# The first norm and modulation of a decoder layer: other load order, root in two parts, operand rows in halves, second unit as catch-up

### What does this kernel compute?

```python
c_act = jax.nn.silu(c)                                   # c: 1 prompt row, 8 sample rows
mod = (c_act @ w_ada[l] + b_ada[l])[:, None, :]          # w_ada: 1024 x 6144
sh1, sc1, g1, sh2, sc2, g2 = jnp.split(mod, N_MOD, axis=-1)
h = rmsnorm(x, norm1_g[l]) * (1 + sc1) + sh1             # x: 1024 prompt rows, 8 sample rows, width 1024
y, ... = mixer(h, ...)                                   # z = h @ w_in, 17 column blocks of 128, then heads
x = x + g1 * y
h = rmsnorm(x, norm2_g[l]) * (1 + sc2) + sh2
x = x + g2 * (jnp.square(jax.nn.relu(h @ w_ff1[l])) @ w_ff2[l])
return rmsnorm(x, final_g), ...
```

### Which lines change?

The loads go x0 to x3, the small vectors, w_ada column 0, x4 to x7, w_in of unit 0, w_ada columns 1 to 3, w_in of unit 1, columns 4 to 7 (before: all of x, vectors, columns 0 and 1, w_in of unit 0, ...); four of the later w_ada loads now come after w_in of unit 2. The root is taken by ScalarE from the sums directly, rows 0 to 5 first, then 6, 7 and the sample rows; the diagonals follow it. Transposes, copies and column 0 are ordered to match. The operand rows of each block (VectorE, ScalarE, VectorE) are made in two halves of 512. Unit 0 takes each block as it comes, with the columns one block ahead; unit 1 follows from block 3 on (`SECOND_AT`). ScalarE makes the high part of unit 0's weights after the spread copies, and that of unit 1's after block 2. The w_ada multiplications between units start after unit 2, no longer after unit 1, and their turning is one or two units later, through a buffer of its own. Core of the diff:

```diff
     for i in range(KD):
         chunk(("x", i), "V")
-    chunk("states", "V")
+        if i == 4:
+            chunk("states", "V")
...
-ADA_AFTER = {1: 4, 2: 4, 3: 3, 4: 3, 5: 2}
-COLS_AHEAD = 3
+ADA_AFTER = {2: 4, 3: 4, 4: 3, 5: 3, 6: 2}
+SECOND_AT = {3: (0,), 4: (1, 2), 5: (3, 4), 6: (5,), 7: (6,), 8: (7,)}
...
+        mod_later = span(YAB_AT + 4096, 512)
...
-            for i in range(KD):
+            def load_x(i):
                 sp.dma_start(xrow[:, i, :], x_prompt[0, i * P:(i + 1) * P, :]).then_inc(x_loaded[i], 16)
+            for i in range(4):
+                load_x(i)
...
             load_ada(0)
+            for i in range(4, KD):
+                load_x(i)
+            load_w(0)
             load_ada(1)
-            load_w(0)
             load_ada(2)
             load_ada(3)
             load_w(1)
-            for q in range(4, KD + ADA_SLOTS):
+            for q in range(4, KD):
                 load_ada(q)
-            q = KD + ADA_SLOTS
+            q = KD
...
-                if k == LAG:
+                if k == 3:
...
+            def row_root(cols):
+                act.wait_ge(sumsq_ready, sums)
+                return nc.scalar.activation(rstd[:, cols], sumsq[:, cols], ACT.Sqrt, bias=eps[:], scale=1.0 / D)
...
+                for half in range(2):
+                    cols = slice(512 * half, 512 * half + 512)
+                    act.wait_ge(hpre_ready, 2 * k + half + 1)
+                    nc.scalar.activation(hhi[:, k, cols], wk[1 + k % 2][:, cols], ACT.Identity,
+                                         bias=modT[:, k, 0:1]).then_inc(hhi_ready, 1)
...
+            act.wait_ge(const_ready, 7)
+            act.wait_ge(c_loaded, 32)
+            nc.scalar.activation(csig[:], crow[:], ACT.Sigmoid).then_inc(csig_ready, 1)
+            act.wait_ge(xs_loaded, 16)
+            row_sum(KD, slice(0, S), xsrow[:])
+            for i in range(5):
+                x_sum(i)
+            copy_states()
             cols_to_rows(0)
-            high_of(0)
-            spread_copy(1, CHUNK_AT["norm1"], 0)
+            x_sum(5)
+            row_root(slice(0, 6)).then_inc(first_root, 1)
             act.wait_ge(tps_read, 3)
             cols_bias(0)
-            spread_copy(1, CHUNK_AT["norm1"], 1)
-            spread_copy(1, CHUNK_AT["norm1"], 2)
+            x_sum(6)
+            x_sum(7)
+            row_root(slice(6, R)).then_inc(root_ready, 1)
+            for t in range(NT):
+                spread_copy(1, CHUNK_AT["norm1"], t)
+            high_of(0)
             cols_to_rows(1)
             for k in range(KD):
+                h_high(k)
                 if k + 1 < KD:
                     cols_bias(k + 1)
-                h_high(k)
                 if k + 2 < KD:
                     cols_to_rows(k + 2)
-                if k == 1:
+                if k == 2:
                     high_of(1)
...
+            copy_x(0)
+            copy_x(1)
+            dve.wait_ge(csig_ready, 1)
+            nc.vector.tensor_tensor(csig[:], crow[:], csig[:], ALU.mult).then_inc(c_ready, 1)
+            copy_x(2)
+            copy_x(3)
+            dve.wait_ge(tps_full, 1)
+            nc.vector.tensor_copy(cT[:], tps[:, 192:448].rearrange("p (k r) -> p k r", k=KD)).then_inc(tps_read, 1)
+            nc.vector.tensor_copy(vecT[:], tps[:, 0:84]).then_inc(tps_read, 1)
+            nc.vector.tensor_copy(tapT[:], tps[:, 84:84 + CK * CONV_C]).then_inc(tps_read, 1)
+            copy_x(4)
+            copy_states()
+            copy_x(5)
+            dve.wait_ge(first_root, 1)
+            link(nc.vector.reciprocal(rstd[:, 0:6], rstd[:, 0:6]))
+            diagonal(wk[1], 0, 3)
+            diagonal(wk[1], 3, 6)
+            cols_gain(0)
+            copy_x(6)
+            copy_x(7)
+            dve.wait_ge(root_ready, 1)
+            link(nc.vector.reciprocal(rstd[:, 6:R], rstd[:, 6:R]))
+            sample_diagonal(wk[1])
+            diagonal(wk[1], 6, KD)
+            dve.wait_ge(rstd_ready, NT)
             for k in range(KD):
-                cols_gain(k)
-                if k == 0:
-                    dve.wait_ge(rstd_ready, NT)
+                if k:
+                    cols_gain(k)
                 h_pre(k)
-                if k:
-                    h_low(k - 1)
-            h_low(KD - 1)
+                h_low(k)
...
+                    if c == 1:
+                        mod_to_rows(1)
                     if c == 2:
-                        mod_to_rows(2)
+                        mod_finish(1)
                     convolve(TAPS["ga"][c])
...
+            def cols_step(k, j, out):
+                if k == 0 and j:
+                    low_made(pe, j)
+                for w, x in ((whi, hhi), (wlo, hhi), (whi, hlo)):
+                    if k == 0 and j == 0 and w is wlo:
+                        low_made(pe, 0)
+                    for t in range(NT):
+                        if j == 0 and w is whi:
+                            pe.wait_ge(hhi_ready if x is hhi else hlo_ready, 2 * k + 1 + (t > 0))
+                            if t == NT - 1:
+                                pe.wait_ge(h_sample_ready, k + 1)
+                        last = nc.tensor.matmul(out[:, t, 0:TW], w[:, j, k, :], x[:, k, t * TW:(t + 1) * TW],
+                                                start=(k == 0 and w is whi and x is hhi),
+                                                stop=(k == KD - 1 and x is hlo))
+                if k == KD - 1:
+                    last.then_inc(psum_full, 1)
...
+            pe.wait_ge(const_ready, 3)
+            for i in range(4):
+                turn_x(i)
+            turn_vectors()
+            turn_x(4)
+            turn_states()
+            pe.wait_ge(quarters_ready, 1)
+            pe.wait_ge(tps_read, 3)
+            modulate_cols(0)
+            turn_x(5)
+            transpose_cols(0)
+            turn_x(6)
+            turn_x(7)
+            for t in range(NT):
+                spread(1, CHUNK_AT["norm1"], t)
+            modulate_cols(1)
...
                 if u == 0:
-                    pe.wait_ge(quarters_ready, 1)
-                    pe.wait_ge(tps_read, 3)
-                    modulate_cols(0)
-                    spread(1, CHUNK_AT["norm1"], 0)
-                    transpose_cols(0)
-                    spread(1, CHUNK_AT["norm1"], 1)
-                    spread(1, CHUNK_AT["norm1"], 2)
-                    modulate_cols(1)
                     freed(n - 2)
                     freed(n - 1)
-                    products_of_two(0, [chunk_of(n), chunk_of(n + 1)], COLS_AHEAD, cols_and_sample)
+                    for k in range(KD + 1):
+                        if k + 1 < KD:
+                            transpose_cols(k + 1)
+                        if k < KD:
+                            cols_step(k, 0, chunk_of(n))
+                        if k + 2 < KD:
+                            modulate_cols(k + 2)
+                        for later in SECOND_AT.get(k, ()):
+                            cols_step(later, 1, chunk_of(n + 1))
```

More of the change, by code:

```diff
@@ L280, in decoder_trunk @@
         vecT = sb("vecT", [P, 84])
+        eps = sb("eps", [P, 1])
         tapT = span(7 * N + PAD, CK * CONV_C)
@@ L458, in decoder_trunk @@
         root_ready = sem("root_ready")
+        first_root = sem("first_root")
         diag_ready = sem("diag_ready")
@@ L796, in _ @@
             const(nc.gpsimd.memset(sumsq[:], 1.0))
+            const(nc.gpsimd.memset(eps[:], EPS))
             for w in work:
@@ L1363, in _, with copy_x @@
                                     ).then_inc(quarters_ready, 1)
-            for i in range(KD):
+            def copy_x(i):
                 n = CHUNK_AT[("x", i)]
-                if i == 4:
-                    dve.wait_ge(csig_ready, 1)
-                    nc.vector.tensor_tensor(csig[:], crow[:], csig[:], ALU.mult).then_inc(c_ready, 1)
                 dve.wait_ge(psum_full, n + 1)
@@ L1435, in h_pre @@
             def h_pre(k):
[L1437 to L1440, removed]
-            def h_low(k):
[L1444 to L1448, removed]
+                for half in range(2):
+                    cols = slice(512 * half, 512 * half + 512)
+                    if k >= 2:
+                        dve.wait_ge(hlo_ready, 2 * (k - 2) + half + 1)
+                    nc.vector.scalar_tensor_tensor(wk[1 + k % 2][:, cols], xT[:, k, cols], A1[:, k, 0:1],
+                                                   wk[0][:, cols], ALU.mult, ALU.mult).then_inc(hpre_ready, 1)
+            def h_low(k):
+                for half in range(2):
+                    cols = slice(512 * half, 512 * half + 512)
+                    dve.wait_ge(hpre_ready, 2 * k + half + 1)
+                    dve.wait_ge(hhi_ready, 2 * k + half + 1)
+                    nc.vector.scalar_tensor_tensor(hlo[:, k, cols], wk[1 + k % 2][:, cols],
+                                                   modT[:, k, 0:1], hhi[:, k, cols].bitcast(F32),
+                                                   ALU.add, ALU.subtract).then_inc(hlo_ready, 1)
```

(47 more changed lines are left out.)

111 lines of the change are left out of this document (39 added, 72 removed).

### What did one profiled run look like?

One profiled execution on the slowest core, in us unless ns is written; L12 is line 12 of the kernel. 1 busy time (PEld: TensorE's weight loads), 2 busy tenths in 40 slices (PEclk: granted clock), 3 DMA queues, 4 the chain that ended last, 5 costly groups with the idle time before them and its releaser, 6 DMA issues.

```text
span 1068.5 us, 19321 instructions
## 1 busy us (share of the span) xinstructions
PE 1035.0 (97%) x7843; PEld 1004.8 (94%) x7843; DVE 830.1 (78%) x1213; ACT 434.6 (41%) x637; POOL 226.6 (21%) x225
## 2 busy tenths in 40 slices
PE   6899999999999899999999999999999999999996
PEld 5687899999999798999999999999999999999996
DVE  5687799885466987877677677789988988988866
ACT  6531122221334556555555554574342442442221
POOL 3720000000102100000000000044554554554500
PEclk8899999999989889999999999999999999999999
DMA  9979734433336522734544444487545445326212
GB/s 283 338 233 365 215 71 99 98 74 79 85 68 176 138 80 70 220 111 151 158 134 151 132 159 131 151 270 232 170 132 180 132 130 176 106 81 218 79 55 106
DMA packets 118243, 161.21 MB, mean 151 GB/s; under 512 B 6946, under 2 KB 80105, under 8 KB 116090
## 3 DMA queue, kind: packets, MB, share of 16 engines
q1 hardware_dynamic: 112263, 146.25, 43.1%
q0 software_dynamic: 5808, 13.17, 6.8%
q10 hardware_dynamic: 82, 0.55, 0.2%
HBM read 110.40 MB, written 37.44 MB: 138 GB/s over the span
## 4 chain that ended last, share of the span: by engine, by line
PE 84%; DVE 8%; DMA 2%; issue 2%; SPq 2%; ACT 1%; DVEq 0%; ACTq 0%
PE banks L2415 27%; PE banks L2530 24%; PE banks L2183 22%; PE banks L2570 3%; PE banks L2203 2%; DMA plain<-in_w_ada 1%; SPq L602 1%; PE banks L2214 1%; PE banks L2300 1%; DVE split L1977 1%; DMA plain<-in_w_in 1%; PE banks L2602 1%; PE banks L2278 1%; DVE split L1719 1%; DVE xT L2021 0%
## 5 line engine op out<-in xcount | busy, mean ns | idle before, releaser
L2415 PE MATMUL banks<-split 128*128 128x262 f32 x2688 | 333.6, 286 | 4.4 <-DVE gate_s L1565 2.9
L2415 PEld LDWEIGHTS banks<-split 128*128 128x128 f32 x2688 | 330.8, 191 | 7.0 <-DVE gate_s L1565 3.5
L2530 PE MATMUL banks<-split 128*128 128x258 f32 x2352 | 283.2, 283 | 3.3 <-DVE xT L2021 1.6
L2530 PEld LDWEIGHTS banks<-split 128*128 128x128 f32 x2352 | 282.6, 189 | 3.8 <-issue 2.1
L2183 PEld LDWEIGHTS banks<-split 128*128 128x128 f32 x1656 | 263.1, 190 | 8.1 <-issue 4.4
L2183 PE MATMUL banks<-split 128*128 128x344 f32 x1656 | 267.4, 323 | 2.5 <-DVE gate_s L1565 2.2
L886 POOL TENSOR_TENSOR split<-plain,split 128x512 fp32r<-128x512 f32 x98 | 149.1, 1547 | 462.8 <-ACT split L1122 462.8
L1122 ACT ACTIVATE split<-plain 128x1024 fp32r<-128x1024 f32 (+1 forms) x120 | 112.4, 948 | 174.2 <-PE banks L2530 138.0
L2024 DVE TENSOR_TENSOR xT<-xT,banks 128x516 f32<-128x516 f32 x180 | 123.1, 686 | 27.9 <-PE banks L2530 23.3
L1505 DVE SCALAR_TENSOR_TENSOR plain<-plain 128x1023 f32<-128x1023 f32 (+14 forms) x90 | 114.2, 1269 | 2.9
L1977 DVE TENSOR_TENSOR split<-plain,split 128x524 fp32r<-128x524 f32 x106 | 96.9, 919 | 2.1 <-ACT split L1210 1.8
(11 more groups left out here) (243 smaller groups left out, 825.7 us busy)
## 6 DMA issues: line engine op xcount, KB each, us to landing
plain<-hid_home SPq DMA_DIRECT2D x106, 262.0 KB, 3.6
hid_home<-xT SPq DMA_DIRECT2D x102, 262.0 KB, 3.6
plain<-in_w_ff SPq DMA_DIRECT2D x18, 1024.0 KB, 6.5
plain<-in_w_ada SPq DMA_DIRECT2D x16, 1024.0 KB, 7.9
plain<-in_w_ff SPq DMA_DIRECT2D x56, 256.0 KB, 3.8
plain<-in_w_in SPq DMA_DIRECT2D x17, 512.0 KB, 4.5
plain<-in_w_ada SPq DMA_DIRECT2D x16, 512.0 KB, 6.8
split<-plain POOLq DMA_DIRECT2D x15, 512.0 KB, 4.5
```

Source lines behind the costliest of these rows:

```text
L2415: last = nc.tensor.matmul(banks[:, bank + t, 0:width], weight(p, w, i), operand(p, x, pieces[n], t, width), start=(p in FIRST_OF_CHAIN and ...
L2530: last = nc.tensor.matmul(banks[:, bank + t, 0:QT], weight(p, h, 2 * kb + jj), halves(queue_piece(e, x))[:, t, 0:QT], start=(p in FIRST_OF ...
```

### What were the times without the change?

| what | value |
|---|---|
| median of 3 executions | 1071.26 us (1070.36 to 1071.30) |
| span of the profiled execution | 1068.5 us |
| TensorE matmul busy | 1035.0 us (97%) |
| VectorE busy | 830.1 us (78%) |
| ScalarE busy | 434.6 us (41%) |
| GpSimd busy | 226.6 us (21%) |
| TensorE busy in 0 to 10, 10 to 20, 20 to 30, 30 to 40 us | 5.22, 6.31, 9.00, 6.80 us |
| granted clock in these four stretches | 1.00, 0.83, 0.83, 0.66 |
| TensorE busy in 40 to 60 us, its clock | 20.00 us, 1.00 |
| TensorE busy in 70 to 80, 80 to 90 us | 9.67, 9.42 us |
| moved by the DMA engines in 20 to 30, 30 to 40, 40 to 50 us | 283, 310, 343 GB/s |

### Did it help?

Run time went up by 2.4%.

| | before | after |
|---|---|---|
| median of 4 executions | 1071.28 us (1070.36 to 1075.21) | 1098.21 us (1093.52 to 1098.42) |
| ratio | | 1.0242, 95% interval 1.0217 to 1.0266 |
| span of the profiled execution | 1068.5 us | 1091.7 us |
| TensorE matmul busy | 1035.0 us | 1040.9 us |
| end of units 0 and 1 | 68.31 us | 86.05 us |

Slower by 27 us; the prediction had +2. The profiled execution of after was the fastest of its four, so the traces account for 23.2 us of it. Of these, 17.9 lie in the first two products ("the pair", units 0 and 1): they take 48.6 us in place of 30.7 and begin 0.2 us earlier.

A forecast was written before the change was run, and what follows sets the result against it. TensorE was taken to bound the stretch from unit 0 to unit 2. Earlier first product -1.7, new gap +4.5, savings against it -0.8 gave +2.0 us: 1073.2 us, range 1069.5 to 1076.5.

The forecast's parts named there:

- +2: Whole kernel: earlier first product, new gap before unit 2 and savings against it sum to +2.0 us, slower.
- TensorE's rows follow each other almost without a gap once unit 0 runs: Units 0 and 1, 37.66 us to unit 2: TensorE bounds them, so only an earlier first product can gain.
- The first product: Start of unit 0: chain begins at 28 us, first product at 33 us (31 to 34), 4.7 us earlier.
- net gain of 1.7 us: Start of unit 0: 4.7 us earlier, less about 3 us for two columns and a turning now behind it.
- a little shorter: Chain before unit 0, ScalarE to sample columns: 7.6 us before, a little less with rows in halves.
- the wait for the spread copies: Before unit 0: the high part of its weights waits for the spread copies; no size of its own given.
- The gap before unit 2: Between units 1 and 2: two blocks (2.9 us) left against an 8.1 us chain; TensorE idle about 5 us, or 4.

The follow-up runs named there:

- three repairs of the new order: Changed kernel with unit 0's high part early, the column of block k+2 ahead of block k, unit 1's low part behind block 3's sample columns: 1083.62 us.

### Why was the prediction wrong?

**The outcome and its main cause.** The change made the kernel 27 us slower (1071.3 to 1098.2 us). The main cause is TensorE's new order of the first two products, with each block's modulation columns only one block ahead of it, where they had been three ahead. Put into the old kernel alone this order took 1101.8 us against 1070.5; with the old order put back alone, the changed kernel took 1080.6. With one block of depth given back and nothing else it took 1088.5. The other half of the new order, the second product as catch-up behind the first, cost 4.5 us by itself in the old kernel (1074.0 against 1069.5).

**The step that failed.** The prediction said that TensorE's rows follow each other almost without a gap once unit 0 runs, so that the change could only shift the start and open a gap before unit 2. That is true of the old order and was carried over to the new one. In the changed kernel the first two products take 48.6 us, before 30.7. TensorE is idle for 9.9 us of it, 6.7 of them in two waits for GpSimd; the same work keeps it busy 5.4 us longer, more than half of that at the lower clock; the other 2.7 us are columns that used to lie ahead. The chain from a column to the operands (ScalarE's copy, turning, bias, gain, rows in two steps, sample columns on GpSimd) had been covered by three blocks of TensorE work; one block does not cover it. A block that waits also holds the column that queues behind it, and with it the w_ada loads: in 42 to 47 us the DMA engines moved 8 GB/s, before 338. No wait of TensorE in these two products was for a load. Setting the column ahead of the block gave 7.7 us back.

**The first product.** Forecast at 33 us, as a chain (high part of the weights on ScalarE, low part and sample columns on GpSimd) that begins at 28 us, with a net gain of 1.7 us. Its first two matmuls ran at 37.5 and 38.0 us and the third at 42.3, when GpSimd had ended. The chain's length was right, 6.7 us against the 7.6 of before "a little shorter". Its begin was 7.5 us too early: ScalarE makes the high part of the weights at 35.45, behind all row sums and spread copies. The prediction had named the wait for the spread copies and put no time to it; and the row sums 5 to 7 wait behind copies that wait for TensorE, which then runs at 1.2 GHz (grant 0.50 in 24 to 30 us). With that high part made earlier the third matmul ran at about 38 us, and the kernel took 1090.8 us.

**GpSimd's other long instruction.** Not in the prediction. The low part of the second product's weights (2.4 us) delays either the sample columns behind it or VectorE's rows beside it (2.9 to 3.5 us where 1.4 is usual). Moved behind the next sample columns it changed nothing (1098.7 us): the block that it had held was done 2.7 us earlier, and the next column and block lost that again at the lower clock.

**The gap before unit 2.** Forecast at about 5 us, since only two blocks of the second product were left to cover the 8 us way from the end of the first to unit 2; measured 5.08. This term was right, in size and in reason; two things were missing. After it unit 2 ran at a lower clock, 13.28 us instead of 11.61. And filling it again with the w_ada work that had stood there gave nothing (1098.4 us). The loads that this work releases then run beside the summing transfer of unit 2's weights, and unit 2 started 11.1 and not 7.9 us after the end of unit 0; in the old order that transfer leads these loads by 2 us. Another 2.1 us were lost later, where the next w_ada work waited for a VectorE copy that the change had moved. With that copy put back too, in a kernel with three repairs of the new order, the step gave 2.9 us (1083.6 to 1080.7).

**The clock.** The two long waits cost twice in the new order: seven matmuls took 2.35 us after a wait of 3.8 us, nine took 1.69 us in full flow, and a column 1.94 in place of 1.07. The grant in 42 to 47 us was 0.50, that is 1.2 of 2.4 GHz. The Trainium skill, page "TensorE: Matmul & The Clock Gate", section "HAM oscillation — how this bites in real kernels", describes a loop whose work per round is shorter than its wait for a DMA, and which starts every round at the lower clock. The trace agrees for two of the eight blocks, those that wait for GpSimd (grant 0.50 in 42.2 to 44.6 and in 61.1 to 63.4 us); the blocks between them ran at 0.96 to 1.00.

**What is small.** Loads in the new order alone: 1070.1 against 1069.5 us. Rows in halves alone: 1071.1 against 1069.6. With the block order and the later w_ada work as before, and ScalarE's high part made early, the rest of the change costs 0.4% (1072.4 against 1069.6), most of it a first product 3 us late.

**What stays open.** A kernel with the old block order, the old w_ada work and the early high part, in which all row sums and roots were made ahead of ScalarE's other copies, scattered from 1069.8 to 1082.5 us. Its mean granted clock was 0.988 in the shortest execution and 0.973 in the longest, so the scatter goes with time spent at the lower clock; why that differs from one execution to the next stays open. The executions of the changed kernel fall at 1093.5 and about 1098.3 us; the trace is of the faster, so 4 of the 27 us are not accounted for. The kernel that differs from it only in the w_ada work behind these two products was traced in an execution of 1098.2 us: there they end at 88.6 us and not at 86.1, with block 1 at the lower clock too (nine matmuls in 3.01 us). Columns one block ahead with the old interleaving of the two products was not run, so the cost of depth alone is known only from giving a block back (9.7 us) and from the catch-up alone. Whether making the second product's low part by a transfer, off GpSimd's compute, would save the one-block order was not tried.

### What carries over to other kernels?

When the lead of a producer chain is cut (three blocks to one), price the whole chain from the consumer's block back to its first instruction, on every engine, with the longest foreign instruction that can stand in it, and compare it with the work of one block; an engine that showed no idle time under the old lead says nothing of the new one. Never queue the producer's next step behind the consumer's wait on the same engine. And an instruction that fills a gap may release loads that lengthen the very transfer that made the gap.

### What did the runs show of the hardware?

- VectorE's pair of two-input instructions over 128x512 took 1.42 us alone and 2.94 to 3.52 us when a 128x1024 subtraction ran on GpSimd beside it; the latter took 2.36 us in one place, 2.56 and 2.88 in others.
- TensorE's granted clock fell within an idle stretch and also without a long one. In the changed kernel the engine stopped at 38.5 us; the grant was 1.00 in 39 to 40 and 0.50 in 41 to 42 us. It was 0.50 again in 57.5 to 58 us, ahead of the 2.85 us wait, when the longest idle piece since 48 us had been 0.92 us. Sixteen small column matmuls took 1.07 us at the higher level and 1.94 at the lower.
- From the issue of a summing transfer of 512 KB to the product that waits for it it was 4.7 to 4.9 us without loads beside it or with four 1 MB loads issued 2 us behind, and 7.9 to 8.1 us with these loads issued within 0.7 us. A second summing transfer 2 us behind the first stood in both a slow and a quick case.
